# Prefix state update interleaved with the projections of head 0, and a deeper, reordered norm loop

## The diff under test

1. The norm loop (`norm_gen`) issues loads ahead by as many tiles as it has input buffers less one, and emits the next tile's Square, then this tile's scaling and transposes, and only then the next tile's reciprocal root. The first norm stage has three input buffers in place of two; the second keeps two.
2. The prefix's k, v and scaled k (`kP`, `vP`, `kwp`) move to the top of SBUF; the prefix weights `wkP`, `wvP` move down, to addresses that the first norm stage's buffers use too.
3. The state updates become a generator and are interleaved with head 0's projections, one update after each projection group. They use banks 2 and 4 to 7 in place of 0 to 7. The running maxima (16 steps) and the small loads are now emitted ahead of them.
4. The third weight slot overlaps the prefix data; its load for head 0 is emitted after the updates, and so are the small computations for the short sequences (`sample_scalars`, whose body is unchanged).

```diff
         def norm_gen(tiles, dst3, xs, xb):
-            r = norm_stats(tiles[0][0], tiles[0][1], xs[0], xb[0])
+            nx, nb = len(xs), len(xb)
+            nt = len(tiles)
+
+            def load(i):
+                S.dma("sp", xs[i % nx][0:tiles[i][1], :], x[tiles[i][0]:tiles[i][0] + tiles[i][1], :])
+
+            for i in range(min(nx - 1, nt)):
+                load(i)
+            ss = sumsq(xb[0][0:tiles[0][1], :], xs[0][0:tiles[0][1], :], tiles[0][1])
+            r = rsqrt(ss, 1.0 / DM, tiles[0][1])
             for i, (r0, n, c0) in enumerate(tiles):
-                rn = None
-                if i + 1 < len(tiles):
-                    rn = norm_stats(tiles[i + 1][0], tiles[i + 1][1], xs[(i + 1) % 2], xb[(i + 1) % 2])
-                norm_apply(r, n, dst3, c0, xs[i % 2], xb[i % 2], psTs[i % 2])
+                if i + nx - 1 < nt:
+                    load(i + nx - 1)
+                ssn = None
+                if i + 1 < nt:
+                    n1 = tiles[i + 1][1]
+                    ssn = sumsq(xb[(i + 1) % nb][0:n1, :], xs[(i + 1) % nx][0:n1, :], n1)
+                xt, xbf, psT3 = xs[i % nx], xb[i % nb], psTs[i % 2]
+                S.ts("dve", xbf[0:n, :], xt[0:n, :], r[0:n], None, ALU.mult)
+                for kc in range(16):
+                    S.tr(psT3[:, kc, 0:n], xbf[0:n, kc * 128:(kc + 1) * 128], identB[0:n, 0:n])
+                rn = rsqrt(ssn, 1.0 / DM, tiles[i + 1][1]) if ssn is not None else None
+                S.tt("dve", dst3[:, :, c0:c0 + n], psT3[:, :, 0:n],
+                     gT.unsqueeze(2).broadcast_to([128, 16, n]), ALU.mult)
                 r = rn
                 yield
...
-        nrm0_x = [B.alloc([128, DM], F32) for _ in range(2)]
+        nrm0_x = [B.alloc([128, DM], F32) for _ in range(3)]
...
-        kP = B.alloc([128, 4, 8, 256], BF16)
-        vP = B.alloc([128, 4, 8, 512], BF16)
-        m_w = B.p
+        q_1c = B.q
+        kP = B.hi([128, 4, 8, 256], BF16)
+        vP = B.hi([128, 4, 8, 512], BF16)
+        kwp = [B.hi([128, 256], BF16) for _ in range(2)] * 2
+        q_P = B.q
         wkP = [B.alloc([128, 16, 256], BF16)] * 2
         wvP = [B.alloc([128, 16, 512], BF16) for _ in range(2)]
-        kwp = [B.alloc([128, 256], BF16) for _ in range(2)] * 2
...
         def state_update(h, ktile, vtile, slot, kw, n=128):
             S.ts("dve", kw[0:n], ktile, gst[0:n, slot, 4 + h:5 + h], None, ALU.mult)
-            un = bank(4 + h)[:, 0:2]
+            un = bank(2)[:, 2 * h:2 * h + 2]
             for dc in range(2):
                 S.mm(un[:, dc:dc + 1], kw[0:n, dc * 128:(dc + 1) * 128], onesB[0:n, 0:1], True, True)
             for dc in range(2):
-                U = bank(h)
+                U = bank(4 + h)
                 S.mm(U, kw[0:n, dc * 128:(dc + 1) * 128], vtile, True, True)
...
-        for tt in range(8):
-            for h in range(4):
-                state_update(h, kP[:, h, tt, :], vP[:, h, tt, :], tt, kwp[h])
+        def prec_gen():
+            for tt in range(8):
+                for h in range(4):
+                    state_update(h, kP[:, h, tt, :], vP[:, h, tt, :], tt, kwp[h])
+                    yield
...
-        wslots = [B.alloc([128, 16, 512], BF16) for _ in range(3)]
+        wslots = [B.alloc([128, 16, 512], BF16) for _ in range(2)]
...
+        wslots.append(B.alloc([128, 16, 512], BF16))
...
-            wload(wo, w_in[:, COL_O + h * 512: COL_O + (h + 1) * 512])
+            if h > 0:
+                wload(wo, w_in[:, COL_O + h * 512: COL_O + (h + 1) * 512])
...
         for h in range(4):
-            interleave(proj_gen(h), sample_gen(h - 1) if h > 0 else None, every=2, lead=3)
+            if h == 0:
+                interleave(proj_gen(0), prec_gen(), every=1, lead=1)
+                wload(wslots[2], w_in[:, COL_O:COL_O + 512])
+                sample_scalars()
+            else:
+                interleave(proj_gen(h), sample_gen(h - 1), every=2, lead=3)
```

More of the change, by code:

```diff
@@ L669, in build @@
         B.p = m_h
-        ghbc = B.alloc([128, 512], F32)
+        B.q = q_1c
         S.dma("pool", maskq.rearrange("p a b -> p (a b)"), cMq.partition_broadcast(128).rearrange("p a b -> p (a b)"))
@@ L681, in build @@
         vtok = B.alloc([128, 9, 512], BF16)
+        assert B.p <= q_P, ("head-0 projection buffers overlap the prefix k/v", B.p, q_P)
+        wslots.append(B.alloc([128, 16, 512], BF16))
+        ghbc = B.alloc([128, 512], F32)
         Zbf = B.alloc([128, 2, 512], BF16)
@@ L702, in build @@
         m_1c_end = B.p
[L704 to L719, removed]
         mnew_sm = B.alloc([16, 4], F32)
         dec_sm = B.alloc([16, 4], F32)
-        S.tr(tps[0:16, 384:388], mnewT, identF[0:4, 0:4])
@@ L723, in build @@
[L723 to L727, removed]
         wkS = B.alloc([64, 4], F32)
-        S.tt("dve", wkS, dmbS, bLS, ALU.add)
-        S.tt("dve", wkS, wkS, mtok, ALU.subtract)
-        S.act(wkS, wkS, AF.Exp)
         BD = B.alloc([4, 4, 16], F32)
-        S.tt("dve", BD, decT.unsqueeze(1).broadcast_to([4, 4, 16]),
-             identF[0:4, 0:4].unsqueeze(2).broadcast_to([4, 4, 16]), ALU.mult)
@@ L735, in build, with sample_scalars @@
-        drep = bank(6)[:, 0:64]
-        S.mm(drep, onesF[0:4, :], BD.rearrange("p a b -> p (a b)"), True, True)
-        S.copy("dve", decR, drep)
+        def sample_scalars():
+            tps = bank(7)
+            S.tr(tps[0:4, 128:192], dmbS[0:64, 0:4], identF[0:64, 0:64])
+            mxT = small[0:4, 0:16]
+            S.add("dve", lambda e_: e_.reduce_max(mxT, tps[0:4, 128:192].rearrange("p (s j) -> p s j", j=4), AX.X),
+                  w=[mxT], r=[tps[0:4, 128:192]])
+            S.tr(tps[0:4, 256:320], bLS[0:64, 0:4], identF[0:64, 0:64])
+            bLT = small[0:4, 16:32]
+            S.copy("dve", bLT, tps[0:4, 256:320].rearrange("p (s j) -> p s j", j=4)[:, :, 0])
+            mnewT = small[0:4, 32:48]
+            S.tt("dve", mnewT, mprevT, mxT, ALU.max)
+            S.tt("dve", mnewT, mnewT, bLT, ALU.add)
+            S.dma("sp", mS.rearrange("s h -> h s"), mnewT, allow_slow_non_contiguous=True)
+            decT = small[0:4, 48:64]
+            S.tt("dve", decT, bLT, mprevT, ALU.add)
+            S.tt("dve", decT, decT, mnewT, ALU.subtract)
+            S.act(decT, decT, AF.Exp)
+            S.tr(tps[0:16, 384:388], mnewT, identF[0:4, 0:4])
+            S.copy("dve", mnew_sm, tps[0:16, 384:388])
+            S.tr(tps[0:16, 400:404], decT, identF[0:4, 0:4])
+            S.copy("dve", dec_sm, tps[0:16, 400:404])
+            mtok = tps[0:64, 416:420]
+            S.mm(mtok, selT, mnew_sm, True, True)
+            S.tt("dve", wkS, dmbS, bLS, ALU.add)
+            S.tt("dve", wkS, wkS, mtok, ALU.subtract)
+            S.act(wkS, wkS, AF.Exp)
+            S.tt("dve", BD, decT.unsqueeze(1).broadcast_to([4, 4, 16]),
+                 identF[0:4, 0:4].unsqueeze(2).broadcast_to([4, 4, 16]), ALU.mult)
+            drep = bank(6)[:, 0:64]
+            S.mm(drep, onesF[0:4, :], BD.rearrange("p a b -> p (a b)"), True, True)
+            S.copy("dve", decR, drep)
```

## What the kernel has to compute

```python
h = _rmsnorm(x, g_pre_mix)
proj = h @ w_in
u_pool, q, k, v, o_pre, i_pre, f_pre, gate_pre = jnp.split(proj, split_idx, axis=-1)
...
# mLSTM, chunk by chunk, for each head
wk = jnp.exp(bL[..., None] - b + ig - m_new[..., None])
C_new = decay[..., None, None] * C + jnp.einsum('bhj,bhjd,bhje->bhde', wk, k, v)
n_new = decay[..., None] * n + jnp.einsum('bhj,bhjd->bhd', wk, k)
```

## The kernel as it stood

| what | us |
|---|---|
| time, median of 3 runs (lowest, highest) | 3510.45 (3506.09, 3828.52) |
| the profiled execution: time; span of its slowest core | 3507.26; 3505.3 |
| PE busy; DVE busy; ACT busy; POOL busy | 2733.5; 883.3; 642.1; 480.3 |
| start of the last prefix tile's product with gT, and its length | 107.52, 2.29 |
| first prefix state update starts; running maxima after the last one start | 366.42; 480.46 |
| head 0's first projection matmuls start | 504.61 |
| head 0's last v eviction starts | 586.58 |

### Profiler output for the unedited kernel

One profiled execution on the slowest core, in us unless ns is written; L12 is line 12 of the kernel. 1 busy time (PEld: TensorE's weight loads), 2 busy tenths in 40 slices (PEclk: granted clock), 3 DMA queues, 4 the chain that ended last, 5 costly groups with the idle time before them and its releaser, 6 DMA issues.

```text
span 3505.3 us, 48953 instructions; the slowest of 8 cores (3474.1 to 3505.3 us)
## 1 busy us (share of the span) xinstructions
PE 2733.5 (78%) x17240; PEld 1479.7 (42%) x17240; DVE 883.3 (25%) x1737; ACT 642.1 (18%) x1270; POOL 480.3 (14%) x565
## 2 busy tenths in 40 slices
PE   1688348686676775644999978799999997999788
PEld 0455114243232331221444434344444445999543
DVE  2221431323333234246111114311111110000144
ACT  1111001414315125111111114300000000100121
POOL 0000000000010000141222200122222211101011
PEclk9999559798898986676999989899999998999898
DMA  6432243434535423714976843577777768856442
GB/s 122 97 85 43 27 52 49 61 131 84 96 127 74 128 76 76 177 23 49 121 76 64 81 101 120 96 74 73 73 73 73 73 61 115 127 93 105 140 150 81
DMA packets 478664, 310.56 MB, mean 89 GB/s; under 512 B 313385, under 2 KB 443369, under 8 KB 470488
## 3 DMA queue, kind: packets, MB, share of 16 engines
q0 software_dynamic: 435456, 210.57, 45.2%
q1 hardware_dynamic: 42968, 96.87, 9.4%
HBM read 403.04 MB, written 63.50 MB: 133 GB/s over the span
## 4 chain that ended last, share of the span: by engine, by line
PE 69%; DVE 8%; DMA 7%; ACT 6%; issue 6%; SPq 1%; POOL 1%; DVEq 0%; ACTq 0%; POOLq 0%
PE ps L108 68%; DVE big L153 4%; ACT big L129 3%; DVE big L132 2%; DMA big<-sC 2%; ACT big L812 2%; DMA big<-x 1%; PE ps L112 1%; DVE big L146 1%; DMA big<-w_out 1%; ACT L129 1%; DMA big<-w_down 1%; SPq L105 1%; DMA big<-w_in 1%; DMA CS<-big 1%
## 5 line engine op out<-in xcount | busy, mean ns | idle before, releaser
L108 PE MATMUL ps<-big 128*128 128x512 bf16 (+9 forms) x16462 | 2660.7, 323 | 442.9 <-ACT big L812 97.3
L108 PEld LDWEIGHTS ps<-big 128*128 128x128 bf16 (+2 forms) x16462 | 1418.9, 101 | 1665.9 <-issue 683.9
L129 ACT ACTIVATE big<-ps 128x512 f32<-128x512 f32 (+6 forms) x415 | 200.3, 485 | 1555.8 <-PE ps L108 1552.7
L132 DVE TENSOR_TENSOR big<-big,ps 128x512 f32<-128x512 f32 (+6 forms) x271 | 146.3, 542 | 968.5 <-PE ps L108 920.8
L112 PE MATMUL ps<-big 128*128 128x128 bf16 (+4 forms) x778 | 79.1, 260 | 320.1 <-DVE big L146 139.2
L153 DVE SCALAR_TENSOR_TENSOR big<-big,ps 128x512 f32<-128x512 f32 x324 | 192.7, 636 | 255.5 <-PE ps L108 232.4
L105 POOL DMA_DIRECT2D big<-w_in x122 | 107.3, 881 | 984.6 <-PE ps L108 750.0
L112 PEld LDWEIGHTS ps<-big 128*128 128x128 bf16 (+4 forms) x778 | 61.5, 118 | 350.3 <-issue 345.2
L132 DVE TENSOR_TENSOR big<-big 128x512 bf16<-128x512 f32 (+17 forms) x248 | 170.3, 688 | 35.3 <-DMA big<-sm 10.7
L158 DVE COPY big<-ps 128x256 f32<-128x256 f32 (+12 forms) x130 | 48.1, 371 | 492.3 <-ACT big L129 345.8
L129 ACT ACTIVATE big<-big 128x1 f32<-128x1 f32 (+9 forms) x221 | 104.7, 474 | 183.0 <-DVE big L161 72.3
(11 more groups left out here) (37 smaller groups left out, 423.1 us busy)
## 6 DMA issues: line engine op xcount, KB each, us to landing
big<-sC SPq DMA_DIRECT2D x64, 512.0 KB, 4.0
CS<-big POOLq DMA_DIRECT2D x64, 512.0 KB, 4.4
big<-w_in POOLq DMA_DIRECT2D x24, 1024.0 KB, 17.4
big<-x SPq DMA_DIRECT2D x24, 1024.0 KB, 5.6
big<-w_gate POOLq DMA_DIRECT2D x88, 256.0 KB, 6.2
big<-w_up POOLq DMA_DIRECT2D x88, 256.0 KB, 7.2
big<-w_down POOLq DMA_DIRECT2D x32, 704.0 KB, 14.7
big<-w_in POOLq DMA_DIRECT2D x32, 512.0 KB, 8.6
```

Of the source, the lines that this page charges most:

```text
L108: return self.add("pe", lambda e: e.matmul(out, lhsT, rhs, start=start, stop=stop, **kw), w=[out], r=[lhsT, rhs])
L129: return self.add(eng, lambda e: e.activation(out, in_, func, **kw), w=w, r=r)
L132: return self.add(eng, lambda e: e.tensor_tensor(out, in0, in1, op), w=[out], r=[in0, in1])
```

## Forecast, written ahead of the run

It took TensorE to wait, in all three changed places, for chains through other engines. Savings of 25 us (opening), 17 (prefix projections) and 38 (interleaving) sum to 80, giving 3430, shaded to 3433 us; range 3406 to 3464.

## On the chip

Run time went down by 2.3%.

The kernel after takes 3431.83 us (median) against 3510.19 before; the ratio is 0.977, with a 95% interval of 0.9759 to 0.9781: 78 us less by the medians, 81 by the ratio.

| mark | before | after | gained up to here | gained in this stretch |
|---|---|---|---|---|
| end of the last prefix norm product | 109.81 | 67.51 | 42.3 | 42.3 |
| end of the prefix projections' matmuls | 355.75 | 280.16 | 75.6 | 33.3 |
| transpose of the first short-sequence norms (behind head 0's projections and the o matmuls) | 589.92 | 506.04 | 83.9 | 8.3 |
| end of the span | 3505.3 | 3424.1 | 81.2 | -2.7 |

A forecast was written before the change was run, and what follows sets the result against it.

The forecast's parts named there:

- Opening loop: Opening normalisation: with three buffers and the new order a tile costs some 5.8 us, not 8.7; 8 x 2.9 = 23 us less.
- First load: Opening normalisation: prefix weights wait for the input buffers, clearing the queue for the first load; perhaps 8 us, 25 counted in all.
- Prefix projections: Prefix projections: of each tile's TensorE stop for Square and scaling, only scaling stays; 8 x 2.2, about 17 us less.
- Interleaving: State updates among head 0's projections: VectorE's part hides under projection matmuls; Proj end from 589 to about 551, 38 us less.
- The terms named: Interleaved part: 8 us running maxima in front, 84 projection matmuls, about 70 TensorE waits, another 10 for late o weights.
- The stage itself: Interleaved stage: projection matmuls take 84 us, and TensorE waits about 2.2 us in each of 32 steps, 70 us.
- The strongest way to slower: Interleaved stage: waits hold the clock at 0.50, not 0.88; 84 us of matmuls become 168; 3530 us with late prefix weights.

## Review

### Why the prediction was right, and where its terms were not

The forecast was 3433 us, and 3431.83 was measured, but that close a hit is luck: the opening and the prefix projections gave 75.6 us where 42 were forecast, the interleaving 8.3 where 38 were, and the two errors nearly cancel.

**Main cause of the outcome.** The new order of the norm loop, in which a tile's scaling and transposes no longer stand behind the next tile's Square, gives most of the gain. In the old order VectorE worked on the next tile's sum of squares before it scaled this tile, so that this tile waited for the next one's load and Square. Put alone into the kernel before (with its third buffer), it took the time to 3463.74 us, ratio 0.9838, which is 57 us less, and head 0's projections were done 57 us sooner; the kernel after with the old loop and two buffers took 3490.58, ratio 0.9911, 31 us less than before. With the new order but only two input buffers the kernel after took 3433.31 us, the same as with three: the order does it, not the deeper prefetch. Next come the weights that now wait for the norm buffers' space, worth some 19 us, and the interleaving, 8.

- *Opening loop, 23 us from closer tiles.* Right: from the first load's landing to the last product 71.4 us became 49.4, with tiles 5.6 us apart (5.8 forecast).
- *First load, perhaps 8 us, less something for late prefix weights; 25 in all.* The mechanism, that weights which wait clear the way for the first load, was right and the size too small: the first tile's processing started at 18.24 in place of 38.55 us, 20.3 sooner. Of these, 8.5 are the load itself (9.30 in place of 17.83 us) and 11.8 lie ahead of it, where SP needed 15.6 us to issue three small loads before and 3.8 after. The weights delayed no matmul: the projections began 9.4 us after the last product, at 76.92, as they did before (109.81 and 119.20). With the norm buffers moved off the weights' addresses, so that the weights loaded at once, it started at 37.60 again and the kernel took 3456.55 us, 18 more by the ratios. The Trainium skill, page "DMA: Bandwidth & Descriptors", section "Queues, rings and completion order", says that each DMA engine takes turns between the queues that have work for it, by the packet. The trace agrees in kind, in that one queue's loads slow another's; no run here shows the turns themselves. Beside the weights, which are on GpSimd's queue, a 2 KB load on SP's took 16.2 us, without them 5.7.
- *Prefix projections, 17 us.* The forecast counted only the stops: 8 x 2.2. These measured 19.1 (TensorE waited 40.3 us for the scaling before, 21.2 after). It left out the clock, a term that it put at nothing without a reason: with shorter stops the mean granted clock rose from 0.92 to 0.99, and the matmuls took 14.2 us less. With the old loop in the kernel after it was 0.92 again, with the new loop alone in the kernel before 0.99, so the clock goes with the loop. That it goes by way of the stops is read from the traces: the clock fell behind each of the eight stops of 4.30 to 7.09 us before, and after only behind the one of 5.04, not behind the eight of 1.86 to 2.15.
- *Interleaving, 38 us.* Here the forecast failed; the interleaving gave 8.3. It was to bring the end of the projections from 589 to 551. The terms named (8 of running maxima, 84 of projection matmuls, 70 of waits, 10 for the o weights) make 172, which leads from 366, where the state updates began, to 538; the stated 551 held 12 more that no term named. Measured from the start of the running maxima to the end of the projections and the o matmuls: 215.2 us. Two waits for weights make up the difference. The q weights for head 0 are issued at 286.96, behind the mask's load, which waits for the gate computation to release its space; the first group's second half starts at 313.15, some 14 us after the running maxima end at 299.2. The forecast had no term for that. The overlap of the address ranges of q and k has a part in it, since q's second half had landed at 299.67 and the group still waited for k's; no run takes that away alone. And the o weights' second half, whose space the updates use, waits for the last update, then loads together with head 1's weights: 24.66 us in the chain, where 10 were forecast. With the mask's load moved behind and the scaled k's buffers placed elsewhere, the first group was evicted 11.4 us sooner and the projections and the o matmuls ended 21.6 sooner; the kernel took 3416.3 us, ratio 0.9702 against 0.977. There 6.4 us of the o weights' wait came back as a wait for another small load, and how much of the 21.6 reaches the end, 10 us by the profiled executions or 24 by the ratios, is open.
- *The stage itself*, 84 us of projection matmuls and 70 of waits, was sized nearly right, by two errors that partly offset each other: with both waits for weights taken away it took 167 us (299.0 to 466.4). TensorE was busy for 113 of them, since the updates' own matmuls, which no term named, took some 29 beside the projections' 84, and it stood still for 54, not 70.
- *The strongest way to slower*, a clock of 0.50 in the interleaved stage, did not come: the mean was 0.90, and matmuls of projections and updates together took 110 us in the stage, where 168 were feared for the projections alone.

Not settled: the 2.7 us of the gain that the kernel loses between the end of head 0's projections and the end of its span.

### What to carry to other kernels

In a loop where several engines work in order, look first at what each engine's next instruction stands behind: here emitting this tile's scaling ahead of the next tile's reduction gave more (over 50 of the 78 us) than the third buffer (2.6) and the interleaving (8.3) together. Where work is moved under other work, the loads that the moved-up stage needs must move up too, and what stands ahead of them in their queue and which addresses they share decide that. Prefetch that is not needed yet delays the load that is: here making the weights wait was worth some 19 us.

### What the runs showed of the hardware

- The granted clock of a dense stage moved with short stops: nine stops of 40.3 us together in 236.55 us went with a mean of 0.92, nine of 21.2 in 203.24 with 0.99. It fell to 0.50 behind each of the nine stops of 4.30 to 7.09 us in the two kernels, and behind none of the nine of 1.86 to 2.15; sixteen transposes behind a stop took 1.86 us in the first case and 1.05 in the second. Here the shorter stops gave 19.1 us by themselves and 14.2 more by the clock.
- The interleaved stage, with a stop of 1 to 2 us after every group of matmuls, kept a mean granted clock of 0.90; the state updates by themselves had run at 0.50 throughout.
- A 2 KB load took 16.2 us beside bulk weight loads from another queue, and 5.7 us without them. Issuing was slower too: three loads of 2 to 4 KB took 6.36, 7.11 and 2.10 us to issue beside the weights, and 2.78, 0.58 and 0.43 without.
